# A gated delta rule and two transformer layers on one core: values, queries and scores moved behind the start of the small blocks' transfers, and eight products of ones taken out

## What was changed

Code of one stretch is written in another order, and some waits move with it.

PE: `turn_heads` is split. The tile loop keeps the keys (`turn_keys`) and the products of keys with keys. A second loop, `turn_rest`, turns values and queries, each pass behind `vs_ready` of the pass before it, with one piece behind each and the products of keys with queries (`query_products`, now into banks 3 and 4). Before the first turned inverse PE waits for the scores (`qkd_ready`); the eight products of ones are gone. `later` gives 20 pieces in groups 0 and 1 and 16 in groups 2 and 3. The two waits at a group's end moved into the next group.

```diff
         for t in range(TILES):
             rows(t)
-            turn_heads(t)
+            turn_keys(t)
...
             products(t)
             take(fill, 2 if G == 0 and t < 2 else 1)
+        if G > 0:
+            pe.wait_ge(S.ot_ready, 8 * G)
+        for t in range(TILES):
+            turn_rest(t)
+            take(fill, 1)
+            if t == 2:
+                pe.wait_ge(S.kt_ready, TILES * (G + 1))
+                pe.wait_ge(S.dec_ready, TILES * (G + 1))
+            if t > 1:
+                query_products(t - 2)
         take(fill, 99)
-        busy(pe, pb[turn_bank(0)], 8)
+        pe.wait_ge(S.vs_ready, TILES * (G + 1))
+        pe.wait_ge(S.qkd_ready, 4 * (G + 1))
...
-        fill, later = fills[G], islice(fills[G + 1], 14 if G + 1 < GROUPS else 16)
+        fill, later = fills[G], islice(fills[G + 1], 20 if G + 2 < GROUPS else 16)
...
-            if i > STEPS_INNER:
+            if i >= STEPS_INNER:
                 take(later, 1)
...
-            if x is None:
-                take(later, 1)
-            else:
+            if x is not None:
                 answer(n, x, tiles)
+            take(later, 1)
...
-            take(later, 2)
+            take(later, 2 if n in (2, 3, 4) else 1)
...
-            if x is not None:
-                if x == 0:
-                    pe.wait_ge(S.qkd_ready, 4 * G + 4)
+            if x is None:
+                take(later, 1)
+            else:
                 inner(n, x, tiles)
-        pe.wait_ge(S.oa_ready, 4 * G + 4)
-        pe.wait_ge(S.ot_ready, 8 * G + 8)
```

```diff
         for t in range(TILES):
             decays(t)
             squares(t)
...
+        act.wait_ge(S.bt_ready, TILES * G + TILES + CREDIT)
+        for t in range(TILES):
+            values(t)
         act.wait_ge(S.dve_step, (NORM_STEPS + SMALL_STEPS) * G + 2 * TILES)
         nc.scalar.activation(K.knorm[:, :, :], K.ssq[:, :, 0:2], ACT.Sqrt).then_inc(S.knorm_ready, 1)
-        act.wait_ge(S.bt_ready, TILES * G + TILES + CREDIT)
...
-            if more and i in (0, 12, 16):
-                act_head(act, G + 1, {0: 1, 12: 2, 16: 3}[i])
-            if more and i in (1, 13, 17):
-                act_center(act, G + 1, {1: 3, 13: 4, 17: 5}[i])
+            if more and i in (6, 14, 17):
+                act_head(act, G + 1, {6: 1, 14: 2, 17: 3}[i])
+            if more and i in (7, 15):
+                act_center(act, G + 1, {7: 3, 15: 4}[i])
```

```diff
         for t in range(TILES):
             norms(t)
-            if t < 4:
-                scores(t)
             system(t)
         split_lo(dve, s + 1, 1, 1024)
...
+        for t in range(4):
+            take(conv, 1)
+            query_sums(t)
...
-        if more:
-            take(conv, 4)
         split_lo(dve, s + 2, 0, 1024)
...
         invert()
         if more:
             split_lo(dve, s + 3, 1, 1024)
             split_lo(dve, s + 4, 0, 1024)
-            take(conv, 8)
...
+        dve.wait_ge(S.kk_ready, (TILES + 1) * (G + 1))
+        for t in range(4):
+            scores(t)
+        take(conv, 2)
...
-            take(conv, 1)
+            take(conv, 1 if i < STEPS_INNER else 2)
...
             if n < 5:
+                take(conv, 3 if n < 3 else 2)
                 new_state(n, (f, b))
-                take(conv, 3 if n < 3 else 2)
```

More of the change, by code:

```diff
@@ L520, in make_first_memory @@
     at += 2048
+    K.qsq = put("query_squares", [128, 2, 2, 128], F32, at - 4096)
     K.bt = [put(f"system{t}", [128, 4, 128], F32, at + 2048 * t) for t in range(3)]
@@ L539, in make_first_memory @@
     K.decs = [K.dec, put("decay_odd", [128, 4, 128])]
-    K.junk = put("square_junk", [128, 4, 128])
-    at += 2048
+    K.junk = put("square_junk", [128, 2, 128])
+    at += 3072
     end = at
@@ L857, in decays @@
             act.wait_ge(S.arg_ready, n + 1)
-            act.wait_ge(S.bt_ready, n - 1 + CREDIT)
+            out = K.qkd[:, t, :, :] if t < 4 else K.decs[t - 4][:, :, :]
             for c in range(4):
                 at = 8 * (c // 2) + 2 * G + c % 2
-                last = nc.scalar.activation(K.decs[t % 2][:, c, :], pb[4][:, 128 * c:128 * c + 128], ACT.Exp,
-                                            bias=K.ncum[:, t, at:at + 1])
+                last = nc.scalar.activation(out[:, c, :], pb[4][:, 128 * c:128 * c + 128], ACT.Exp, bias=K.ncum[:, t, at:at + 1])
             last.then_inc(S.dec_ready, 1)
@@ L954, in act_group @@
                 state_out(x, (f, b))
+            if more and n == 1:
+                act_center(act, G + 1, 5)
             if more and n == 3:
@@ L1209, in dve_group @@
                                 wide(K.n2[:, :, :], 2, 2), ALU.mult).then_inc(S.tail_ready, 1)
+        for t in range(4):
+            take(conv, 1)
+            query_sums(t)
+        step.link(nc.vector.tensor_scalar(K.ssq[:, 0:4, 2:4], K.ssq[:, 0:4, 2:4], EPS, None, ALU.add))
         step.link(nc.vector.tensor_scalar(K.fq[:, 2 * G:2 * G + 2, :].rearrange("p j t -> p t j"), K.ssq[:, 0:4, 2:4], 128 * EPS, None,
                                           ALU.mult))
[L1212 to L1213 removed]
         split_lo(dve, s + 2, 0, 1024)
@@ L1319, in dve_group @@
             if n < 5:
+                take(conv, 3 if n < 3 else 2)
                 new_state(n, (f, b))
-                take(conv, 3 if n < 3 else 2)
-            if n == 4 and more:
+            elif more:
                 split_lo(dve, s + 6, 0, 1024)
@@ L1563, in pe_group, with turn_keys, turn_rest @@
             pe.wait_ge(S.rows_kept, MOD_BLOCKS + 3)
-        def turn_heads(t):
+        def turn_keys(t):
             n = TILES * G + t
-            lo = 128 * t
             if t > 0:
                 pe.wait_ge(S.kt_ready, n)
-            for c in range(4 if t < 4 else 2):
-                src = keys(G, c) if c < 2 else queries(G, c - 2)
-                last = nc.tensor.transpose(pb[3][:, 128 * c:128 * c + 128], src[:, lo:lo + 128], K.ident[:, :])
+            for j in range(2):
+                last = nc.tensor.transpose(pb[3][:, 128 * j:128 * j + 128], keys(G, j)[:, 128 * t:128 * t + 128], K.ident[:, :])
             last.then_inc(S.tk_ready, 1)
+        def turn_rest(t):
+            n = TILES * G + t
             if t > 0:
@@ L1577, in turn_heads, with query_products @@
             for j in range(2):
-                last = nc.tensor.transpose(pb[7][:, 128 * j:128 * j + 128], K.hv[HEAD_SLABS.index((2, j))][:, lo:lo + 128], K.ident[:, :])
-            last.then_inc(S.tv_ready, 1)
+                last = nc.tensor.transpose(pb[7][:, 128 * j:128 * j + 128], K.hv[HEAD_SLABS.index((2, j))][:, 128 * t:128 * t + 128],
+                                           K.ident[:, :])
+            if t < 4:
+                for j in range(2):
+                    last = nc.tensor.transpose(pb[7][:, 256 + 128 * j:384 + 128 * j], queries(G, j)[:, 128 * t:128 * t + 128],
+                                               K.ident[:, :])
+            last.then_inc(S.tv_ready, 1)
+        def query_products(t):
+            for j in range(2):
+                a = 256 * (t % 2) + 128 * j
+                last = nc.tensor.matmul(pb[3 + t // 2][:, a:a + 128], keys(G, j)[:, 128 * t:128 * t + 128],
+                                        queries(G, j)[:, 128 * t:128 * t + 128], start=True, stop=True)
+            if t == 3:
+                last.then_inc(S.kk_ready, 1)
         def rows(t):
@@ L1597, in products @@
                 pe.wait_ge(S.bt_ready, n - 1 + CREDIT)
-            lo = 128 * t
             for j in range(2):
-                key = keys(G, j)[:, lo:lo + 128]
+                key = keys(G, j)[:, 128 * t:128 * t + 128]
                 last = nc.tensor.matmul(pb[5 + t % 2][:, 128 * j:128 * j + 128], key, key, start=True, stop=True)
-                if t < 4:
-                    last = nc.tensor.matmul(pb[5 + t % 2][:, 256 + 128 * j:384 + 128 * j], key, queries(G, j)[:, lo:lo + 128],
-                                            start=True, stop=True)
             last.then_inc(S.kk_ready, 1)
```

49 lines of the change are left out of this document (29 added, 20 removed).

## The program it belongs to

```
def _gated_delta_rule(q, k, v, g, beta, s0):
    ...
    a_mat = jnp.where(strict, jnp.einsum('bhncd,bhnsd->bhncs', kb, k) * decay, 0.0)
    ...
    sol = lax.linalg.triangular_solve(eye + a_mat, rhs, left_side=True, lower=True, unit_diagonal=True)
    ...
    qk = jnp.einsum('bhncd,bhnsd->bhncs', q, k) * decay
    def step(state, inp):
        v_new = u_i - jnp.einsum('bhcd,bhdv->bhcv', w_i, state)
        o_i = (jnp.einsum('bhcd,bhdv->bhcv', q_i, state) + jnp.einsum('bhcs,bhsv->bhcv', qk_i, v_new))
        state = state * jnp.exp(gl_i)[..., None, None] + jnp.einsum('bhcd,bhcv->bhdv', k_i, v_new)
```

## Baseline

| | us |
|---|---|
| median of 3 runs | 3002.99 (2998.97 to 3005.89) |
| the profiled execution | 3003.65 |
| its span (first to last instruction) | 3001.3 |
| PE matmul busy in the span | 2901.6 (97%) |
| DVE, ACT, POOL busy | 2128.3, 1394.4, 455.7 |
| mean granted clock of PE | 0.989 |

### One profiled run, no edit

One profiled execution on the slowest core, in us unless ns is written; L12 is line 12 of the kernel. 1 busy time (PEld: TensorE's weight loads), 2 busy tenths in 40 slices (PEclk: granted clock), 3 DMA queues, 4 the chain that ended last, 5 costly groups with the idle time before them and its releaser, 6 DMA issues.

```text
span 3001.3 us, 50795 instructions
## 1 busy us (share of the span) xinstructions
PE 2901.6 (97%) x18548; PEld 2497.8 (83%) x18548; DVE 2128.3 (71%) x3193; ACT 1394.4 (46%) x2305; POOL 455.7 (15%) x356
## 2 busy tenths in 40 slices
PE   7999999889999999999999999999999999999998
PEld 3888888777799988777799988799888777899886
DVE  5677676455699745987799745899547886899545
ACT  3645555454366522334456522566323334566322
POOL 0113112184600010000300012100110000200012
PEclk9999999999999999999999999999999999999998
DMA  6212022123222322232323323233223222323322
GB/s 258 64 42 63 24 55 61 34 84 116 98 98 98 105 96 81 93 96 77 99 98 106 107 97 109 72 105 111 88 88 97 94 78 85 105 98 112 106 95 73
DMA packets 97244, 275.09 MB, mean 92 GB/s; under 512 B 35712, under 2 KB 36864, under 8 KB 95760
## 3 DMA queue, kind: packets, MB, share of 16 engines
q1 hardware_dynamic: 94016, 267.89, 27.3%
q10 hardware_dynamic: 2768, 4.25, 0.5%
q0 software_dynamic: 320, 1.05, 0.1%
HBM read 267.88 MB, written 5.28 MB: 91 GB/s over the span
## 4 chain that ended last, share of the span: by engine, by line
PE 84%; DVE 6%; ACT 3%; issue 2%; DMA 0%; ACTq 0%; DVEq 0%; POOL 0%; SPq 0%; POOLq 0%
PE bank L149 16%; PE bank L151 16%; PE bank L150 16%; PE bank L2053 8%; PE bank L2054 8%; PE bank L2055 8%; PE bank L1616 1%; DVE weights_lo L142 1%; ACT weights_hi L137 1%; PE bank L1679 1%; PE bank L1630 1%; PE bank L2544 1%; PE bank L2565 1%; PE bank L2555 1%; DVE short_conv L1152 1%
## 5 line engine op out<-in xcount | busy, mean ns | idle before, releaser
L142 DVE TENSOR_TENSOR weights_lo<-weights_raw,weights_hi 128x1024 fp32r<-128x1024 f32 (+2 forms) x258 | 396.9, 1538 | 326.5 <-ACT weights_hi L137 323.2
L137 ACT ACTIVATE weights_hi<-weights_raw 128x1024 fp32r<-128x1024 f32 (+2 forms) x250 | 285.3, 1141 | 432.1 <-PE bank L151 425.1
L149 PE MATMUL bank<-x_hi,weights_hi 128*128 128x512 f32 x832 | 336.8, 405 | 4.7 <-DVE x_lo L1943 3.0
L151 PE MATMUL bank<-x_hi,weights_lo 128*128 128x512 f32 x832 | 326.4, 392 | 0.0
L150 PE MATMUL bank<-x_lo,weights_hi 128*128 128x512 f32 x832 | 325.3, 391 | 0.0
L2053 PE MATMUL bank<-sum_hi,block_hi 128*128 128x256 f32 x960 | 270.9, 282 | 4.6 <-ACT bank L2205 3.7
L150 PE MATMUL bank<-hidden_lo,weights_hi 128*128 128x512 f32 x704 | 273.9, 389 | 0.0
L149 PE MATMUL bank<-hidden_hi,weights_hi 128*128 128x512 f32 x704 | 273.9, 389 | 0.0
L151 PE MATMUL bank<-hidden_hi,weights_lo 128*128 128x512 f32 x704 | 273.9, 389 | 0.0
L2054 PE MATMUL bank<-sum_lo,block_hi 128*128 128x256 f32 x960 | 270.5, 282 | 0.0
L2055 PE MATMUL bank<-sum_hi,block_lo 128*128 128x256 f32 x960 | 269.2, 280 | 0.0
(11 more groups left out here) (436 smaller groups left out, 7323.8 us busy)
## 6 DMA issues: line engine op xcount, KB each, us to landing
raw_pair<-w_ff1in SPq DMA_DIRECT2D x42, 1024.0 KB, 4.9
raw_pair<-w_ff2in SPq DMA_DIRECT2D x42, 1024.0 KB, 4.9
weights_raw<-w_mix SPq DMA_DIRECT2D x72, 512.0 KB, 3.5
weights_raw<-w_ff1out SPq DMA_DIRECT2D x32, 704.0 KB, 4.1
weights_raw<-w_ff2out SPq DMA_DIRECT2D x32, 704.0 KB, 4.1
weights_raw<-w_tail SPq DMA_DIRECT2D x42, 512.0 KB, 3.6
mod_weights<-w_mod SPq DMA_DIRECT2D x6, 2048.0 KB, 16.7
weights_raw<-w_dn SPq DMA_DIRECT2D x24, 512.0 KB, 3.7
```

The source lines that it names most:

```text
L137: nc.scalar.activation(K.wh[:, slot, 0:cols], K.raw[:, slot, 0:cols], ACT.Copy).then_inc(S.wh_ready, 1)
L142: nc.vector.tensor_tensor(K.wl[:, slot, 0:cols], K.raw[:, slot, 0:cols], K.wh[:, slot, 0:cols].bitcast(F32), ALU.subtract).then_inc(S.raw_ ...
L149: nc.tensor.matmul(out, K.wh[:, slot, a:b], xh, start=start, stop=False)
L151: return nc.tensor.matmul(out, K.wl[:, slot, a:b], xh, start=False, stop=stop)
```

## Forecast, written ahead of the run

PE's work bounds each first stretch unless the small blocks land later. First stretches +5.3, second +0.4 and clock +4.8 sum to +10.5 us: 3013 against 3002.99, range 2998 to 3021 (3009 to 3021 for the forecast's own case).

## On the chip

Run time stayed within half a per cent, up by 0.39%.

The changed kernel takes 3013.47 us (median of 6 runs, 3011.18 to 3015.14), the kernel before 3001.16 over its 6 runs (2998.97 to 3005.89). The ratio is 1.0039 (95% interval 1.0028 to 1.0051): slower by 0.28 to 0.51%.

The account below looks back on a forecast made before the run.

Parts of the forecast that it names:

- The ones: End of each first stretch: they hide next to nothing; removing them gains at most 1.78 us a group, about 7 in four.
- The tile loop: First stretch: a tile falls from 2.61 to 2.4 us on PE, so the system tiles are ready 2.9 us earlier.
- r5: The sixth tile's first product on PE; in group 1 from 15.6 to about 12.7 us behind the start.
- The wait in the second loop: PE waits for ACT's copy of tile 0's values: 2.9 to 3.0 us, in group 3 taken as 2.8.
- The held inversion: DVE's third split, late through ACT's half, starts the inversion at r5 + 18.4, 4.6 us later against r5.
- The scores: Behind the fifth split, 3.2 us, PE waits for them; end at 50.25 or 52.1 in group 1, 56.4 in group 0.
- The first stretches: Without the clock, groups 0 to 3 change by +4.6, +0.7, −0.9, +0.9 us: sum +5.3, bounds +2.3 to +7.2.
- The second stretch: Six more pieces in groups 0 and 1 mostly fill waits, +0.5 each; together +0.4 us, bounds −1.5 to +2.5.
- The clock: It falls behind the new wait of each first stretch, 1.6 us each; three falls in four, +4.8, bounds 0 to +6.4.
- gaps with work between them don't do it: Clock step: behind group 0's scan PE was busy 2.45 of 5.10 us and the clock stayed at 1.00.
- the sum: Whole kernel: +5.3 + 0.4 + 4.8 = +10.5 us, giving 3013 against the median of 3002.99.

Follow-up runs that it names:

- values first: Changed kernel with tiles 4 and 5 first in the second loop and ACT's split, raw copies and centres one by one between the values: 3001.26 us, ratio 0.9997.
- split first: Changed kernel with ACT's half of the third split moved ahead of the root and the two clears: 3007.49 us, ratio 1.0008.
- splits inside: Changed kernel with values, ACT's split and scores reordered, raw copies and gates' Silus earlier, DVE's third split (three in group 3) inside the inversion: 2984.99 us, ratio 0.9934.
- ones in the wait: Changed kernel with twelve products of ones in each group's wait ahead of the second turning of values: 3009.02 us, ratio 1.0017.
- the scores early: Changed kernel with the scores moved from behind the inversion and fifth split to ahead of the third split: 3006.92 us, ratio 1.0009.
- fewer pieces: Kernel with the splits inside the inversion, with 14 pieces instead of 20 in the second stretches of groups 0 and 1: 2987.18 us, ratio 0.9943.
- three orders mended: Changed kernel with values in front, ACT's split ahead of root and clears, and scores between fourth and fifth split (group 3: behind the sixth): 2997.62 us, ratio 0.9983.

## Looking back

### Why the prediction was right, point by point

The forecast of 3013 and the mechanism hold: slower, by PE's waits, the held inversion, the scores and the clock. Step by step:

- **The ones** hide no landing in the kernel before: right, shown by the kernel without them, whose first stretches are 1.3 to 1.8 us shorter in groups 0 to 2. That 1.1 us of this come back in group 0's second stretch was not in the prediction. In the changed kernel they would have been free in groups 1 and 2, as the one with them shows.
- **The tile loop**: r5 came at 12.3 us in groups 1 to 3 (12.7 said for group 1), 3.3 earlier in group 1 and 3.0 in group 0 (14.1 for 17.1), where 2.9 were said.
- **The wait in the second loop**: 2.95, 2.96, 2.96 and 2.69 us against 2.9 to 3.0 and 2.8, released by ACT's values. That ACT's order makes it is shown by the kernel with values first.
- **The held inversion**: right, and shown by two kernels (split first; splits inside). In group 1 it starts at r5 + 18.15 with ones in the wait, where the clock held, 18.4 were said, and at r5 + 19.6 in the changed kernel. (With the scores early it is r5 + 18.5, but there the scores, which end 0.5 us behind ACT's half of the split, hold it.) This term was a little too small, since I counted the low clock only as PE's time and not as a delay of the values, and so of the split and the inversion.
- **The scores**: they end at 52.65 in group 1, at 56.71 in group 0; 52.1 and 56.4 were the upper ends, and in group 1 I took the middle. The fifth split took 3.68 us and ended 1.08 behind POOL's product, as before, so it did not run free.
- **The first stretches** with the clock: 5.3 + 4.8 = 10.1 said, 11.47 measured. Group 0 came out as +5.0 for +4.6 without the clock, groups 1 and 2 as +2.3 and +0.8 for +0.7 and −0.9, group 3 as +3.4 for +0.9. In group 3 the clock fell a second time, behind a wait of 2.1 us for a gate's Silu that I hadn't in the sum; on the other side, the fall with which this stretch began before (0.96 in the earlier trace rows), and which I let stay, did not come. The upper bounds of the four groups add up to +7.6, not +7.2; nothing hangs on it.
- **The second stretch**: +0.4 said, −1.35 measured, and the inside of this term was wrong. +0.5 in groups 0 and 1 was near (+0.25, +0.29), but not for the reason given: six pieces cost 3.2 us there, not 0.5, and the other orders of the second stretch (places of the pieces, heads, centres, convolution steps, the waits moved) must have gained some 2.9, since 14 pieces take 63.32 in the kernel with fewer pieces and 66.18 in the kernel before. Between these two PE's waits in the stretch fall from 4.5 to 2.6 us; the 0.89 ahead of the next group's first row are gone. Which of the orders gained the rest wasn't tried.
- **The clock**: three falls in four said; four came behind the new wait, and a fifth behind the Silu's. The kernel with ones in the wait shows the price: its first stretches, without these five, are 7.7 us shorter in all, some 1.5 for a fall where 1.6 were said; two falls behind the wait for the scores came in their place, so that the total gains less. One step of the working was wrong: that gaps with work between them don't do it. The kernel before has the same waits at the end of group 1's scan (1.19, 0.56 and 0.89 us), and there the clock fell just behind them:

```profile
351.60:356.70 5.10, 2.45 (x18) 2.12 (x18) 3.08 (x9) 3.15 (x8) 1.45 (x3) 1.00 0.00 0
357.20:360.60 3.40, 3.40 (x16) 3.22 (x16) 0.90 (x2) 2.17 (x7) 2.50 (x3) 0.50 0.27 82
```

The fall is the 0.97 of group 2 in the earlier trace rows, and the first line has the figures of group 0's scan in the earlier trace rows to the digit.

The Trainium skill, TensorE: Matmul & The Clock Gate, Part 1: The HAM clock gate (the "warmup" mystery), has activity as what releases the low level; the products of ones, which do nothing else, agree with it: PEclk is 1.00 in all four first stretches, where the changed kernel has 0.94 to 0.97.

That the sum came within 1 us of the median is partly luck: the first stretches were 1.4 us worse than said, the second 1.75 better, and the kernel before, 3002.99 in the three runs that I had, has a median of 3001.16 over six. Against that the change costs 12.3 us, and 9.3 in the profiles, where +10.5 were said.

### What to carry to other kernels

Work moved under a transfer helps only if nothing that the transfer waits for stands behind it on any engine: here ACT's copies, moved to fill the time, stood in front of the split that DVE does ahead of the inversion, and the inversion came 2.4 us later than before, though its last system tile began 3.6 us earlier. Follow each moved instruction on its queue to the next one that the critical transfer needs. Whether a split that must be done about that time costs less inside the long chain than in front of it differs: 2.9 us less inside in group 3, where three must be done, next to nothing in groups 0 and 1, 1.1 more in group 2. And try the smallest part by itself: one deleted line gained 0.33%. With three orders mended the whole rearrangement gained 0.17%, and it beat the one line only when the raw copies and the gates' Silus were moved too.

### What was not expected of the hardware

The length of PE's wait alone didn't decide whether the clock fell. Behind waits of 2.98 us in groups 1 and 2 of the kernel with early scores it stayed at 1.00, and behind the same waits of 2.96 in the changed kernel it fell to 0.51 and 0.50. Behind two waits of 1.57 us, the windows of groups 1 and 2 of the kernel with values first show once 0.97 over the stretch, with a fall in it, and once 1.00:

```profile
241.03:291.11 50.08, 47.09 (x272) 39.57 (x272) 36.66 (x116) 28.92 (x69) 22.63 (x18) 0.97 0.36 79
357.56:406.33 48.77, 45.50 (x272) 37.99 (x272) 38.02 (x116) 28.92 (x69) 22.91 (x18) 1.00 0.37 85
```

These two stretches have the same program and differ by 1.3 us. The same holds for the wait of 2.08 us, behind which the clock fell in the changed kernel and held in the one with ones in the wait, and for the end of the scan, behind which it held in group 0 and fell in group 1 of the kernel before.

A split on DVE, 1.22 us by itself, took 3.68 beside a product on POOL that had begun before it. POOL in group 1 of the changed kernel:

```profile
286.75 3.67 POOL L1873 TENSOR_TENSOR values<-values,key_norm 128x1536 f32<-128x1536 f32 x1 [22.39 <-DVE small_inverse L1251]
290.39 2.76 POOL L1876 TENSOR_TENSOR decayed_keys<-decayed_keys,tail_by_square 128x1536 f32<-128x1536 f32 x1
293.23 3.62 POOL L1878 TENSOR_TENSOR decayed_keys<-decayed_keys,tail_by_square 128x1536 f32<-128x1536 f32 x1
```

The split at 286.60 began 0.15 us ahead of POOL's first product and took 1.21; the one at 290.55 began 0.16 behind the second and ended 1.08 behind its end. The scores beside POOL's third product, which read a bank, took 3.21, and 3.22 where they stand early and POOL is idle.
